# Modulating turned tokens per partition, and a router on four 32-column tiles

### What is the reference?

```python
def rmsnorm(x, g):
    y = xf * lax.rsqrt(jnp.mean(xf * xf, axis=-1, keepdims=True) + NORM_EPS)
    return y * g
def adaln(cond, w_ada, b_ada):
    mod = jax.nn.silu(cond) @ w_ada + b_ada            # (1024) @ (1024, 6144)
    return jnp.split(mod[:, None, :], 6, axis=-1)
...
sh1, sc1, g1, sh2, sc2, g2 = mods                      # one set for context, one for latent tokens
h = rmsnorm(x, lp["norm1"]) * (1.0 + sc1) + sh1
z = h @ lp["w_in"]                                     # (384, 1024) @ (1024, 4736)
... # two token mixers, merge, w_out, residual: x
h = rmsnorm(x, lp["norm2"]) * (1.0 + sc2) + sh2
logits = h @ lp["w_router"] + lp["b_router"]           # (384, 1024) @ (1024, 32), then top 4 of 32 experts
```

### Which lines change?

x is loaded ahead of the third w_ada slab and turned as soon as it is scaled by its row's rstd, ahead of the last slab's matmuls. norm1 comes in as columns with the conditioning. The modulation rows are turned into columns by four small matmuls, and scale and shift are applied per partition on the turned tokens, by halves of the columns (four of the eight 128-blocks at a time, three token tiles each). The first weight pair is split ahead of this; the projection's quarters 0 and 2 wait for the halves. The bias of w_ada is loaded after the slabs. The router uses four 32-column tiles.

```diff
+modwide = at(work, 3072, CH)
+staged = [at(work, 18432 + i * CH, 4, P) for i in range(4)]
-turned_bank = lambda j, i: B[(0, 2, 6)[j] + i]
+turned_bank = lambda j, i: B[NT * i + j]
...
 weights(("ada", 0))
 weights(("ada", 1))
-weights(("ada", 2))
 for j in range(NT):
     sp.dma_start(xb[:, j, :], src).then_inc(S["xld"], 16)
-sp.dma_start(nrm, a["norm1"].broadcast_to([P, D])).then_inc(S["n1"], 16)
+weights(("ada", 2))
 sp.dma_start(ada_last, src).then_inc(S["adald"], 16)
+sp.wait_ge(S["modld"], 1)
+# the four loads of b_ada, until now ahead of all weights
...
 # TensorE
-for m in range(ADA1):
+for m in range(ADA1 - 1):
     modulation(m)
-for i in range(ADG):
-    pe.wait_ge(S["modrow"], i + 1)
-    for c in range(2):
-        ins = mm(mod_bank[c][i], pick[32 * i:32 * i + 2, c, :], modrow[i][:, 0, :])
 for j in range(NT):
     pe.wait_ge(S["htok"], j + 1)
     for k in range(KC):
         last = tr(turned_bank(j, k // 4)[...], xb[:, j, k * P:(k + 1) * P])
+modulation(ADA1 - 1)
+pe.wait_ge(S["modrow"], ADG)
+for c in range(4):
+    last = mm(B[7][:, 32 + 8 * c:40 + 8 * c], modwide[:, c * P:(c + 1) * P],
+              ident[:, :].rearrange("p (i r) -> p i r", i=ADG)[:, :, 0:2])
...
-                    if t == 0:
-                        pe.wait_ge(S["hTv"], 2 * j + 2)
+                    if t in (0, 2):
+                        pe.wait_ge(S["hTv"], NT * (t // 2) + j + 1)
...
 # route
-last = mm(B[0][:, j * NE:(j + 1) * NE], h2T[j % 2][:, k, :], wrout[:, k, :], k == 0, k == KC - 1)
+for q in range(4):
+    last = mm(B[0][q * HB:(q + 1) * HB, j * NE:(j + 1) * NE], h2T[j % 2][:, k, q * HB:(q + 1) * HB],
+              wrout[:, k, :], k == 0, k == KC - 1)
...
 # ScalarE, then the rest of z_high
 sc.wait_ge(S["htr"], 2 * NT)
+z_high(sc, 0)
+for h in range(2 * NT):
+    i, j = h // NT, h % NT
+    sc.wait_ge(S["condq"], 6 + h)
+    cp(hTp[0][:, 4 * i:4 * i + 4, j * P:(j + 1) * P], staged[h % 4]).then_inc(S["hTa"], 1)
...
 # VectorE, then the rest of z_low
-    L(stt(xb[:, j, :], xb[:, j, :], stat[:, 8 + j:9 + j], nrm, M, M))
+    ts(xb[:, j, :], xb[:, j, :], stat[:, 8 + j:9 + j], None, M).then_inc(S["htok"], 1)
 modulation(0)
+z_low(ve, 0)
+ve.wait_ge(S["condq"], 5)
+for i in range(2):
+    L(cp(shiftc[:, 4 * i:4 * i + 4, :], column(i)))
+    L(stt(scalec[:, 4 * i:4 * i + 4, :], column(2 + i), 1.0,
+          nrmc[:, 4 * i:4 * i + 4].unsqueeze(2).broadcast_to([P, 4, 2]), A_, M))
+def modulated(h):
+    i, j = h // NT, h % NT
+    ve.wait_ge(S["htr"], 2 * j + i + 1)
+    if h >= 4:
+        ve.wait_ge(S["hTv"], h - 3)
+    for q in range(4):
+        k, row = 4 * i + q, min(j, 1)
+        ins = ts(staged[h % 4][:, q, :], turned_bank(j, i)[:, q * P:(q + 1) * P],
+                 scalec[:, k, row:row + 1], shiftc[:, k, row:row + 1], M, A_)
+    ins.then_inc(S["condq"], 1)
+def low_part(h):
+    i, j = h // NT, h % NT
+    ve.wait_ge(S["hTa"], h + 1)
+    tt(hTp[1][seg], staged[h % 4], hTp[0][seg], SUB).then_inc(S["hTv"], 1)
+modulated(0)
+for h in range(2 * NT):
+    if h + 1 < 2 * NT:
+        modulated(h + 1)
+    low_part(h)
```

More of the change, by code:

```diff
@@ L184, in build @@
         rope = sb("rope", [P, 2, 2, 2, 16])
-        condc = sb("condc", [16, P])
+        condc = sb("condc", [24, P])
         condf = sb("condf", [P, 2, 16])
@@ L229, in build @@
                   for i in range(ADG)]
-        nrm = at(work, 9216, D)
-        pick = at(work, 10240, 2, P)
-        mod_bank = [B[0:4], [B[4], B[5], B[7], B[6]]]
+        modwide = at(work, 3072, CH)
+        nrmc = at(work, 12288, KC)
+        shiftc, scalec = (at(work, 12304 + i * 16, KC, 2) for i in range(2))
+        staged = [at(work, 18432 + i * CH, 4, P) for i in range(4)]
         xb = at(work, 14336, NT, D)
@@ L489, in _ @@
             sp.dma_start(condc[8:16, :], a["c"].rearrange("o (k p) -> (o k) p", p=P)).then_inc(S["cond"], 16)
+            sp.dma_start(condc[16:24, :], a["norm1"].rearrange("o (k p) -> (o k) p", p=P)).then_inc(S["cond"], 16)
             sp.dma_start(ident[:, :], a["c_ident"]).then_inc(S["cond"], 16)
-            for i in range(ADG):
-                src = a["b_ada"].rearrange("o (g i n) -> o i g n", i=ADG, n=CH)[:, i, :, :]
-                sp.dma_start(modrow[i], src.broadcast_to([2, ADA // ADG, CH])).then_inc(S["modld"], 16)
             def weights(key):
@@ L527, in _ @@
                 sp.dma_start(xb[:, j, :], src).then_inc(S["xld"], 16)
-            sp.dma_start(nrm, a["norm1"].broadcast_to([P, D])).then_inc(S["n1"], 16)
+            weights(("ada", 2))
             src = a["w_ada"].rearrange("o (k p) n -> p (o k) n", p=P)[:, 2 * (ADA1 - 1):2 * ADA1, 0:ADW]
             sp.dma_start(ada_last, src).then_inc(S["adald"], 16)
+            sp.wait_ge(S["modld"], 1)
+            for i in range(ADG):
+                src = a["b_ada"].rearrange("o (g i n) -> o i g n", i=ADG, n=CH)[:, i, :, :]
+                sp.dma_start(modrow[i], src.broadcast_to([2, ADA // ADG, CH])).then_inc(S["modld"], 16)
             weights(("in", 0))
@@ L658, in _ @@
         def _(gp):
+            gp.memset(modwide, 0.0).then_inc(S["modld"], 1)
             gp.memset(half[:, :], -0.5).then_inc(S["gpn"], 1)
@@ L737, in tr @@
                 return pe.transpose(out, src, ident[0:n, 0:n])
-            pe.wait_ge(S["cond"], 48)
-            tr(B[7][:, 0:16], condc[:, :], 16).then_inc(S["condq"], 1)
-            pe.wait_ge(S["condq"], 5)
+            pe.wait_ge(S["cond"], 64)
+            tr(B[7][:, 0:24], condc[:, :], 24).then_inc(S["condq"], 1)
+            pe.wait_ge(S["condq"], 4)
             def modulation(m, ks=range(2)):
@@ L757, in modulation @@
                         ins.then_inc(S["wdone"], 1)
-            for m in range(ADA1):
+            for m in range(ADA1 - 1):
                 modulation(m)
-            for i in range(ADG):
-                pe.wait_ge(S["modrow"], i + 1)
-                for c in range(2):
-                    ins = mm(mod_bank[c][i], pick[32 * i:32 * i + 2, c, :], modrow[i][:, 0, :])
-                    if i == ADG - 1:
-                        ins.then_inc(S["condq"], 1)
             for j in range(NT):
@@ L772, in _ @@
                         last.then_inc(S["htr"], 1)
+            modulation(ADA1 - 1)
[3 more added lines that the diff above has]
+                          ident[:, :].rearrange("p (i r) -> p i r", i=ADG)[:, :, 0:2])
+            last.then_inc(S["condq"], 1)
             def turn_queries(j):
@@ L1269, in _ @@
             sc.activation(condf[:, 1, :], condf[:, 0, :], ACT.Tanh, scale=0.5).then_inc(S["condq"], 1)
[L1270 to L1274, removed]
-            sc.wait_ge(S["htr"], 2 * NT)
+            sc.wait_ge(S["htr"], 2 * NT)
+            z_high(sc, 0)
[3 more added lines that the diff above has]
+                cp(hTp[0][:, 4 * i:4 * i + 4, j * P:(j + 1) * P], staged[h % 4]).then_inc(S["hTa"], 1)
             def evacuate(i):
@@ L1315, in _ @@
             for t in range(ZQ_GATE + 1):
-                z_high(sc, t)
+                if t:
+                    z_high(sc, t)
                 if t % ZQC == 1 and ZQC < t:
@@ L1524, in _ @@
             ve.wait_ge(S["condq"], 1)
+            L(cp(nrmc, B[7][:, 16:24]))
             cp(condf[:, 0, :], B[7][:, 0:16]).then_inc(S["condq"], 1)
@@ L1529, in _ @@
                0.5, None, M).then_inc(S["condq"], 1)
[L1530 to L1533, removed]
             for j in range(NT):
@@ L1541, in modulation @@
                 if g == 0:
-                    ve.wait_ge(S["modld"], 16 * ADG)
+                    ve.wait_ge(S["modld"], 16 * ADG + 1)
                 ve.wait_ge(S["wdone"], ADG * (g + 1))
@@ L1546, in modulation @@
                     tt(seg, ada_bank[g][32 * i:32 * i + 2, :], seg, A_).then_inc(S["modrow"], 1)
-            ve.wait_ge(S["n1"], 16)
             for j in range(NT):
                 ve.wait_ge(S["rstd"], j + 1)
-                L(stt(xb[:, j, :], xb[:, j, :], stat[:, 8 + j:9 + j], nrm, M, M))
+                ts(xb[:, j, :], xb[:, j, :], stat[:, 8 + j:9 + j], None, M).then_inc(S["htok"], 1)
             modulation(0)
[L1554 to L1578, removed]
+            z_low(ve, 0)
@@ new lines, in _ @@
+            ve.wait_ge(S["condq"], 5)
+            column = lambda i: B[7][:, 32:64].rearrange("p (c i r) -> p i c r", c=4, i=ADG)[:, i, :, :]
+            for i in range(2):
[12 more added lines that the diff above has]
+                ins.then_inc(S["condq"], 1)
@@ L1579, in evacuate @@
+            def low_part(h):
+                i, j = h // NT, h % NT
+                ve.wait_ge(S["hTa"], h + 1)
+                seg = (slice(None), slice(4 * i, 4 * i + 4), slice(j * P, (j + 1) * P))
+                tt(hTp[1][seg], staged[h % 4], hTp[0][seg], SUB).then_inc(S["hTv"], 1)
[4 more added lines that the diff above has]
+                low_part(h)
             def evacuate(i):
@@ L1698, in _ @@
             for t in range(ZQ_GATE + 1):
-                z_low(ve, t)
+                if t:
+                    z_low(ve, t)
```

(2 more changed lines are left out.)

### Where does the old version spend its time?

One profiled execution on the slowest core, in us unless ns is written; L12 is line 12 of the kernel. 1 busy time (PEld: TensorE's weight loads), 2 busy tenths in 40 slices (PEclk: granted clock), 3 DMA queues, 4 the chain that ended last, 5 costly groups with the idle time before them and its releaser, 6 DMA issues.

```text
span 1575.4 us, 51147 instructions
## 1 busy us (share of the span) xinstructions
PE 1375.1 (87%) x20265; PEld 875.3 (56%) x20266; DVE 647.5 (41%) x1443; ACT 207.7 (13%) x478; POOL 132.2 (8%) x290
## 2 busy tenths in 40 slices
PE   4899998988987969999889799889889988978984
PEld 1677666667773445566556455456445545644542
DVE  3564553787878562332222132123223222322324
ACT  0332432312401210000000000000000000000001
POOL 1010010000001011110101011011001101100110
PEclk8899999999998979999999999999999999989997
DMA  9646545000017487998999999999999999999994
GB/s 362 220 170 241 194 145 204 2 3 9 3 56 242 159 331 295 419 391 341 421 421 419 420 420 420 420 420 420 419 421 420 420 420 421 419 420 421 420 418 194
DMA packets 88478, 487.61 MB, mean 310 GB/s; under 512 B 13364, under 2 KB 15848, under 8 KB 35704
## 3 DMA queue, kind: packets, MB, share of 16 engines
q1 hardware_dynamic: 81304, 473.59, 74.3%
q10 hardware_dynamic: 3936, 6.69, 1.2%
q0 software_dynamic: 3168, 6.30, 1.1%
HBM read 482.18 MB, written 6.72 MB: 310 GB/s over the span
## 4 chain that ended last, share of the span: by engine, by line
PE 61%; DMA 27%; DVE 7%; issue 2%; ACT 1%; SPq 1%; POOL 0%; DVEq 0%; ACTq 0%
PE bank L734 44%; PE bank L730 15%; DMA work<-w_moe_in 9%; DMA spare<-w_moe_in 7%; DMA ring<-w_moe_in 7%; PE bank L737 2%; DMA work<-w_moe_out 2%; DMA zbuf<-w_ada 2%; DVE work L1802 1%; DVE work L1781 1%; DVE work L1805 1%; ACT rowc L1265 1%; SPq L601 1%; ACT work L1265 0%; DVE ring L2124 0%
## 5 line engine op out<-in xcount | busy, mean ns | idle before, releaser
L734 PE MATMUL bank<-work 128*32 128x256 f32 x5536 | 353.8, 393 | 28.2 <-DMA work<-w_moe_in 23.8
L734 PE MATMUL bank<-ring,work 128*32 128x256 f32 x4192 | 284.5, 402 | 26.8 <-DMA ring<-w_moe_in 26.2
L734 PEld LDWEIGHTS bank<-work 128*32 128x32 f32 x5536 | 187.3, 110 | 160.2 <-DMA work<-w_moe_in 32.7
L734 PEld LDWEIGHTS bank<-ring,work 128*32 128x32 f32 x4192 | 142.4, 113 | 129.8 <-DMA ring<-w_moe_in 35.9
L734 PE MATMUL bank<-rowc 32*128 32x256 f32 (+1 forms) x2072 | 145.8, 370 | 32.9 <-ACT rowc L1265 19.1
L734 PE MATMUL bank<-parts 128*128 128x512 f32 (+1 forms) x720 | 167.2, 386 | 2.9 <-DVE parts L454 2.9
L730 PE MATMUL bank<-work 64*64 64x64 f32 (+4 forms) x3616 | 138.3, 232 | 16.3 <-DVE work L1805 8.5
L734 PEld LDWEIGHTS bank<-parts 128*128 128x128 f32 x720 | 128.5, 190 | 33.7 <-issue 5.2
L734 PEld LDWEIGHTS bank<-rowc 32*128 32x128 f32 (+1 forms) x2072 | 90.4, 164 | 88.7 <-issue 76.6
L730 PEld LDWEIGHTS bank<-work 64*64 64x64 f32 (+3 forms) x3616 | 117.3, 134 | 35.0 <-issue 14.5
L1492 ACT ACTIVATE work<-work 128x256 f32<-128x256 f32 x64 | 26.7, 418 | 530.9 <-DVE work L2091 530.9
(11 more groups left out here) (274 smaller groups left out, 1232.5 us busy)
## 6 DMA issues: line engine op xcount, KB each, us to landing
work<-w_moe_in SPq DMA_DIRECT2D x108, 1024.0 KB, 22.8
ring<-w_moe_in SPq DMA_DIRECT2D x84, 1024.0 KB, 21.8
work<-w_moe_out SPq DMA_DIRECT2D x64, 1024.0 KB, 24.3
ring<-w_moe_out SPq DMA_DIRECT2D x44, 1024.0 KB, 23.4
ring<-w_ada SPq DMA_DIRECT2D x11, 2048.0 KB, 7.6
zbuf<-w_moe_in SPq DMA_DIRECT2D x22, 1024.0 KB, 26.5
first<-w_moe_in SPq DMA_DIRECT2D x21, 1024.0 KB, 21.5
spare<-w_moe_in SPq DMA_DIRECT2D x21, 1024.0 KB
```

The costliest lines, as they stand in the source:

```text
L734: return pe.matmul(out, l, r, start=start, stop=stop, skip_group_check=True)
```

### How fast was the old version?

| what | value |
|---|---|
| median of the timed runs | 1582.06 us |
| profiled execution | 1577.25 us, span 1575.4 us |
| TensorE busy | 1375.1 us (87%) |
| VectorE / ScalarE busy | 647.5 us (41%) / 207.7 us (13%) |
| chain that ended last | PE 61%, DMA 27%, DVE 7% |
| granted TensorE clock, 20 to 30, 30 to 40, 40 to 50, 50 to 60, 60 to 70 us | 0.73, 0.67, 0.57, 0.83, 1.00 |
| DMA share, 10 to 20, 20 to 30, 30 to 40, 50 to 60, 70 to 80 us | 1.01, 1.02, 1.05, 0.79, 0.09 |
| VectorE tensor-scalar from PSUM, 128x256 | 425 ns |
| VectorE modulation passes, 128x512 | 683 ns |
| VectorE subtraction for the low part, 128x512 | 0.61 us |
| expert matmuls, 128x256 on 128*32, in the chain: 277 in 18.25 us | 66 ns each |

### Faster or slower?

Change in run time: -0.38%.

Nine runs of the changed kernel have a median of 1572.7 us (1568.2 to 1575.84), nine of the kernel before 1578.39 us (1574.31 to 1584.47). The ratio is 0.9962, 95% interval 0.9947 to 0.9978: faster by 6.0 us, between 3.5 and 8.4 (5.7 us by the two medians). The time lies 0.8 us under the range of the prediction, which stood on the three runs of before known then, median 1582.06 us.

What follows compares the result with a forecast made beforehand. The prediction took one chain up to the first input projection as the bound: second quarter near 51.5 against 57.6, 6.1 us, less up to 1.8 us of low clock, about 4.5 us; forecast 1577.6 us, range 1573.5 to 1582.0.

Steps and rivals of the forecast that it cites:

- the second quarter of the contraction: First input projection: second weight pair split behind the whole loop, so it starts only near 51.5 us, after an idle gap.
- low clock: First input projection: up to 1.8 us of slow matmuls paid once more, taken off a 6.1 us gain.
- the level: Time of the kernel before, taken as the three-run median of 1582.06 us; the forecast was 1577.6 us.
- The third slab's matmuls: Modulation matmuls on the third w_ada slab: it lands about 3 us later, so they run from 23.6 to 26.8 us.
- The transposes: The 24 that turn x, ahead of the last modulation matmuls: 246 ns each at low clock, some half, ending near 31.3 us.
- The last modulation: Last modulation matmuls, on TensorE after the transposes: end near 34.3 us.
- The additions: Four additions on VectorE after the last modulation matmuls: 0.7 us each, ending near 37.1 us.
- This low part: First low part of the weights, after the additions: takes the chain to 38.3 us.
- A half tile: Modulation before the first quarter: four tensor-scalars of 0.29 us and a subtraction of 0.61 each, 10.6 us for six.
- The router: Router stage: should give nothing, its last 16 matmuls ending at 573.59 us and VectorE going on at 573.72 without having waited.
- The price of the small matmuls: Router matmuls on 32-column tiles: 20 ns each, so 64 take about 1.3 us in place of 1.97.
- the rival of 66 ns for each: Router: small matmuls cost 66 ns each, as the experts' do, three tiles lose 2.2 us each, giving 1584.4 us; slower: chance 0.08.

### Why the prediction missed its range, and what it had right

**The main cause of the gain.** The kernel before took 20.8 us from the start of the last slab's modulation matmuls (30.92) to the first projection matmul (51.70); with the change it takes 12.0 us (30.50 to 42.53), and the first projection matmul comes 9.2 us earlier. Broadcasting the modulation rows over all partitions, modulating x in twelve passes of 0.68 us and turning x afterwards are gone from this chain. (The prediction counted six such passes; there were two for each half of three tiles, twelve in all, which its sum didn't use.) In their place stand four column products, four operations on 8 columns and, for the first half tile (four 128-column blocks of one token tile), four tensor-scalars, and x is turned before the last modulation matmuls. The rows of the kernel before: the last slab's matmuls in the timeline, the projection in the chain of waits, and the passes as groups (busy time, mean ns of one, idle time before):

```profile
30.92 3.59 PE L730 MATMUL bank<-zbuf,condT 128*2 128x512 f32 x16 [7.00 <-DMA zbuf<-w_ada]
...
51.70 50.86 PE bank L734 x216
...
L1565 DVE TENSOR_TENSOR work<-work,bank 128x512 f32<-128x512 f32 x6 | 3.9, 683 | 0.1
...
L1559 DVE SCALAR_TENSOR_TENSOR work<-bank,work 128x512 f32<-128x512 f32 x6 | 3.8, 683 | 1.7 <-PE bank L730 1.7
```

Only the start of the projection's continuous stretch counts, though, since from there TensorE has no break: its first 216 matmuls ended at 98.98 us in place of 102.56, and 3.6 us of the 9.2 us reached the rest of the kernel. That the loads alone don't make it is shown by the old kernel with the new order of loads (norm1 still broadcast): it kept a chain of 20.1 us, and these matmuls ended 1.0 us earlier, ratio 0.9985. The loads are a part of it all the same. The changed kernel with x loaded late again had them end 1.5 us later than with the change, ratio 0.9983 against 0.9962; with the 0.5 MB of norm1 loaded again they ended 1.2 us later, ratio 0.9975. By the ratios these are 3.3 and 2.1 us, with intervals that overlap. No run has the new chain with all loads as they were, so how the gain divides between the two is not shown.

**Where the rest of the 9.2 us went.** The prediction said that the second quarter of the contraction would be held up because its weights are split behind all six half tiles, and that low clock would be paid again. Both happened. TensorE stood idle for 4.01 us between 48.2 and 52.22 us. Later quarters follow each other every 4.08 us (eight of them between ScalarE's releases at 62.35 and 94.99 us). At that pace the 18 matmuls before the gap, which took 5.67 us, would take 1.6 us less, and the 198 behind it, which took 46.76 us, 1.9 us less. The granted clock was 0.73 between 40 and 50 us, 0.83 between 50 and 60, and 1.00 (2.4 GHz) from 60 on; TensorE had been idle for 5.2 us ahead of the first quarter and for 4.0 ahead of the second. The kernel before paid this once: its 216 matmuls took 50.86 us, 1.9 us above the same pace. So the 9.2 us are the 3.6 that are left, 4.0 of idle time and 1.6 of low clock. With the second weight pair (the high and low part of the second quarter's weights) split after the third half tile there is no gap, and the kernel takes 1567.1 us, ratio 0.9939, its first 216 matmuls ending at 94.05 us.

**The step that failed: the level.** The prediction took 4.5 us, 0.28%, off the three-run median of 1582.06 us, and drew its range around 1577.6. Nine runs of the kernel before have a median of 1578.39 us. The same 4.5 us off that is 1573.9 us; 1572.7 was measured. So the level, which the prediction took over without any room for its spread, accounts for 3.7 us of the miss of 4.9 us, and the size of the gain (5.7 us by the medians, not 4.5) for the rest. The forecast ratio, 0.9972, lies inside the measured interval of 0.9947 to 0.9978. A lower bound 4.1 us under the centre left almost no room for the gain once the level itself had moved by 3.7 us.

**The terms of the sum.**

- The third slab's matmuls were put at 23.6 and began at 23.68. The transposes were to end at 31.3 and ended at 30.6: 24 in 3.36 us, 140 ns each, where the sum had about 190. The last modulation was to end at 34.3 and ended at 32.4, because its matmuls took 1.90 us and not 3.0; in the kernel before, after 7 us of idle time, they had taken 3.59.
- This lead was lost to a step that the prediction left out: the landing of the first chunk of w_in. The additions were done at 35.38 instead of 37.1, but the low part of the first pair, which stands next on VectorE, had to wait until 37.08 for a high part whose weights had come at 35.99. This low part was to end at 38.3 and did end at 38.3. Two wrong terms cancelled; that the sum came out here was luck. That this landing bounds the chain is shown by the run with the 0.5 MB of norm1 put back: the high part of the first pair and both quarters began 1.34 us later, at 37.33, 43.87 and 53.55.
- A half tile takes 1.88 us (four tensor-scalars 1.28, a subtraction 0.60), where the sum had 1.77. So the second quarter began at 52.22 and not at 51.5. The forecast 4.5 us compare with 3.6 at the end of the first 216 matmuls; the missing 0.9 us are mostly this 0.7.

**The router** was put at nothing, because VectorE reaches the logits from its own table building without having waited. With the new router alone the old kernel took 1578.06 us, ratio 1.0009, although a tile's matmuls fell from 1.97 us to 0.76, so on the whole it gave nothing. But in the trace of before the last tile's matmuls end only 0.13 us ahead of VectorE, and that margin doesn't always hold. In the old kernel with its loads reordered, whose router is the old one, the same matmuls took 3.62 us in the profiled execution, with a granted clock of 0.55 between 570 and 575 us, and VectorE waited 1.75 us for them:

```profile
571.62 3.62 PE L730 MATMUL bank<-spare,work 128*128 128x32 f32 x16 [0.69 <-ACT work L1265]
...
575.34 0.26 DVE L1982 TENSOR_TENSOR zbuf<-bank,zbuf 128x96 f32<-128x96 f32 x1 [1.75 <-PE bank L730]
```

None of the five traces with the new router has this wait: there the last tile's matmuls take 0.76 to 1.01 us and end at least 1.9 us ahead. So in some executions the router can save a microsecond or two; how often is not shown.

The price of the small matmuls was forecast too high at 1.3 us for 64; the rival of 66 ns for each is far off at 12 to 16 ns. The Trainium skill, "TensorE: Matmul & The Clock Gate", section "Why this matters for your kernels", has small matmuls in distinct column groups run concurrently, and gives a factor of 2.38 for three tiles of 32 with 512 columns. No run here has the same small matmuls one after another, so these traces show no such factor. The factor of 2.6 from 1.97 to 0.76 us is of another kind: sixteen matmuls on all 128 columns of the array against sixty-four on 32, whose weight loads take 0.65 us in all in place of 1.86.

**What stays open.** The timed gain is 6.0 us with an interval from 3.5 to 8.4, the two traces give 5.2, and only 3.6 of these arise up to the end of the first 216 matmuls, where the code was changed. Between that point and the experts the change loses 0.5 us, and 2.2 us more come from the experts, whose code is the same; over seven profiled executions their time was between 974.9 and 977.1 us, with no relation to the change, so that I take the 2.2 us as scatter between executions. The old kernel with the new router ended its first 216 matmuls at 104.26 us, 1.7 us later than in the trace of before, with the same code up to there: it began them 0.6 us later, and had a granted clock of 0.59 instead of 0.83 between 50 and 60 us. Against that execution the change gains 5.3 us at this point. The timed ratios point the same way: for all six kernels that were run beside the kernel before, they show 0.3 to 2.4 us more gain (or less loss) than the ends of the first 216 matmuls against the trace of before. So that trace may well be one of its luckier starts, and the gain of the start between 3.6 and 5.3 us; one trace of each kernel doesn't settle it.

### What carries over to other kernels?

A chain that is shortened pays only up to the next thing that TensorE waits for: follow the sum to the start of the stretch that has no more breaks, and place the operands of the second step ahead of work that the second step doesn't need. Operations placed late in an engine's order are as much a wait as a dependency is; splitting the second weight pair three half tiles earlier took 3.6 us more off by the ratios, and 4.9 us in the trace. A stage that is off the critical path by 0.1 us in one trace can be on it in the next: look at the margin, and not only at whether there is a wait. And for a forecast of less than half a per cent, the spread between runs of the kernel before must go into the range.

### What did the runs show that I had not expected?

- Column products of almost no width are not free: with the change, eight matmul instructions of 128x8 took 1.88 us in all, behind 3.04 us in which TensorE was idle; the loads of their 128x128 weights take up 1.78 us of it. With x loaded late they took 1.06 us behind the same 3.04 us; the granted clock between 30 and 40 us was 0.76 in the one and 0.83 in the other.
- The scaling of x by its row's rstd fell from 1284 ns with norm1 as a second tensor to 749 ns as a tensor-scalar of 128x1024. By the Trainium skill, "VectorE: DVE Perf Modes", section "Mode 2×_2P — use both read ports for one tensor", a float32 tensor-scalar from SBUF can use both read ports and a two-tensor operation can't; the trace agrees in direction, with a factor of 1.7. The same page rules this mode out for operands in PSUM. The kernel before agrees: its tensor-scalars of 128x512 from SBUF take 424 ns, those of 128x256 from PSUM 425. The tensor-scalars of 128x128 that read the turned tokens from PSUM follow each other at 0.32 us. First the old scaling of x, then the two groups of the changed kernel (busy time, mean ns of one, idle time before):

```profile
L1551 DVE SCALAR_TENSOR_TENSOR work<-work,stat 128x1024 f32<-128x1024 f32 x3 | 3.9, 1284 | 0.1
...
L1569 DVE TENSOR_SCALAR work<-bank,work 128x128 f32<-128x128 f32 x24 | 8.1, 407 | 0.0
...
L1552 DVE TENSOR_SCALAR work<-work,stat 128x1024 f32<-128x1024 f32 x3 | 2.2, 749 | 0.1
```

- The same code had its first 216 projection matmuls end 1.7 us apart in the two traces that have it, with a granted clock of 0.83 in one and 0.59 in the other between 50 and 60 us. A gain of a few microseconds at the start of a kernel can't be read from one pair of traces.
